# Buffer offsets at multiples of 64 bytes, and 1088 tokens in pieces of 368, 368 and 352

**Trace summary.** The page is one execution under the profiler, slowest core; times in us unless marked ns, Lnnn a source line. Parts: engine busy times, 40 slices in busy tenths (PEclk is TensorE's granted clock), DMA queues, the critical chain, the costliest instruction groups (busy, mean ns, idle before and its releaser), DMA issues.

```text
span 598.8 us, 9052 instructions
## 1 busy us (share of the span) xinstructions
PE 581.2 (97%) x3650; PEld 531.2 (89%) x3650; DVE 251.9 (42%) x470; ACT 213.6 (36%) x566; POOL 147.3 (25%) x147
## 2 busy tenths in 40 slices
PE   2999999999999999999999999999999999999996
PEld 2999999999888888889998989989999998888874
DVE  4753216600555555530046757624513435132323
ACT  3343123131555455542264546334423315021011
POOL 3410021231353344241213132106522221010001
PEclk9999999999999999999999999999999999999999
DMA  8430007121110110112112111121112324134131
GB/s 317 130 122 28 1 3 252 62 81 41 36 35 2 36 37 1 35 38 77 36 36 72 54 54 45 47 105 37 42 65 71 102 76 131 45 134 148 70 124 53
DMA packets 23089, 43.08 MB, mean 72 GB/s; under 512 B 2996, under 2 KB 14516, under 8 KB 22904
## 3 DMA queue, kind: packets, MB, share of 16 engines
q1 hardware_dynamic: 23048, 42.51, 21.1%
HBM read 35.47 MB, written 8.01 MB: 73 GB/s over the span
## 4 chain that ended last, share of the span: by engine, by line
PE 96%; DVE 2%; DMA 1%; ACT 0%; SPq 0%; issue 0%; DVEq 0%; POOLq 0%; POOL 0%; ACTq 0%
PE ps L511 51%; PE ps L450 8%; PE ps L452 8%; PE ps L451 8%; PE ps L559 3%; PE ps L597 3%; PE ps L579 2%; PE ps L666 1%; PE ps L700 1%; PE ps L470 1%; PE ps L644 1%; PE ps L678 1%; DMA g_pre_b<-in_g_pre 1%; PE ps L668 1%; PE ps L454 1%; PE ps L455 1%
## 5 line engine op out<-in xcount | busy, mean ns | idle before, releaser
L511 PE MATMUL ps<-x_hl,w_hi 128*128 128x364 f32 (+1 forms) x1200 | 302.6, 332 | 0.5 <-ACT qaT L851 0.5
L511 PEld LDWEIGHTS ps<-x_hl,w_hi 128*128 128x128 f32 x1200 | 210.9, 188 | 8.7 <-issue 7.0
L511 PE MATMUL ps<-x_hl,w_lo 128*128 128x364 f32 (+1 forms) x600 | 197.9, 330 | 0.0
L511 PEld LDWEIGHTS ps<-x_hl,w_lo 128*128 128x128 f32 x600 | 112.8, 188 | 0.1
L306 POOL TENSOR_TENSOR w_lo<-w_raw,w_hi 128x1024 fp32r<-128x1024 f32 x14 | 35.1, 2509 | 88.3 <-ACT w_hi L828 88.3
L899 ACT ACTIVATE prob<-prob,nmx 128x256 f32<-128x256 f32 (+1 forms) x64 | 30.9, 484 | 51.4 <-DVE sd L1195 51.4
L1473 POOL TENSOR_TENSOR prob<-prob,rden 128x1024 f32<-128x1024 f32 (+1 forms) x16 | 28.7, 1791 | 73.3 <-DVE rden L1201 73.3
L450 PE MATMUL ps<-wt_hi,x_hl 128*128 128x324 f32 x128 | 41.7, 326 | 2.2 <-DVE x_hl L1066 1.4
L452 PE MATMUL ps<-wt_hi,x_hl 128*128 128x324 f32 x128 | 40.5, 317 | 0.0
L451 PE MATMUL ps<-wt_lo,x_hl 128*128 128x324 f32 x128 | 40.4, 316 | 0.0
L1523 POOL TENSOR_TENSOR qmT<-qmT,sg 128x364 f32<-128x364 f32 (+1 forms) x24 | 25.0, 1040 | 58.8 <-DVE sg L1376 36.9
(11 more groups left out here) (226 smaller groups left out, 884.0 us busy)
## 6 DMA issues: line engine op xcount, KB each, us to landing
w_raw<-in_w_in_tiles SPq DMA_DIRECT2D x25, 512.0 KB, 3.5
x_raw<-in_x_prompt SPq DMA_DIRECT2D x8, 512.0 KB, 4.2
w_raw<-in_w_out_tiles SPq DMA_DIRECT2D x8, 512.0 KB, 3.3
x_res<-in_x_prompt SPq DMA_DIRECT2D x8, 512.0 KB, 4.2
out_y_prompt<-y_out SPq DMA_DIRECT2D x7, 512.0 KB, 2.9
wt_raw<-in_w_tok SPq DMA_DIRECT2D x4, 648.0 KB, 10.1
Cs<-in_state_C SPq DMA_DIRECT2D x8, 256.0 KB, 2.9
out_C_sample<-Cs SPq DMA_DIRECT2D x8, 256.0 KB, 2.3
```

Of the source, the lines that this page charges most:

```text
L511: last = mm(ps[:, 6 + sub % 2, 0:w], wt, xt, start=(at_ == 0), stop=(at_ == 23))
```

**Old kernel.**

- measured time, median of 3 runs: 600.6 us (600.44 to 600.89)
- span of the profiled execution: 598.8 us
- PE busy: 581.2 us (97%), 3650 matmuls
- PE weight loads busy: 531.2 us (89%)
- DVE, ACT, POOL busy: 251.9, 213.6, 147.3 us
- L511 matmuls (1800) in the chain that ended last: 51% of the span
- L450, L451, L452 in that chain: 8% each
- mean granted TensorE clock: 0.998

**Reference program.**

```python
xn = _rms(x, g_pre)
proj = xn @ w_in
qa, ka, va, za, qm, km, vm, om, zm, ig, fg = jnp.split(proj, SPLIT_POINTS, axis=-1)
att, wk, wv = attend(qa, ka, va, sinks)          # window 128, 8 query heads, 2 kv heads of 64
a_out = att * jax.nn.silu(za)
h, C, n, m = _mlstm(qm, km * (M_HEAD_DIM ** -0.5), vm, i_pre, logf, C0, n0, m0)   # 4 heads of 128
h = _rms(h, g_mh)
m_out = jax.nn.sigmoid(om) * h * jax.nn.silu(zm)
y = jnp.concatenate([a_out, m_out], axis=-1) @ w_out
return x + _rms(y, g_post), (wk, wv, C, n, m)
```

**Change tried.** The allocator of the nine buffers rounds each size up to a multiple of 64 bytes where it rounded to 32. The base, 16512, is 258 times 64. Of the sizes only that of `E`, 4 * 9 * 4 * 129 = 18576 bytes, comes out otherwise: 18592 before, 18624 after. So `D`, `C`, `F` and `GI` began 32 bytes past a multiple of 64 before and begin on one after; `A`, `H`, `K`, `B` and `E` stay where they were.

The pieces of 364, 364 and 360 tokens, which began at tokens 0, 364 and 728, become 368, 368 and 352, at 0, 368 and 736. The sum of the columns is still 1088. The buffer `sg` grows with the widest piece.

```diff
-SUBS = [(0, 364), (364, 364), (728, 360)]
+SUBS = [(0, 368), (368, 368), (736, 352)]
...
     for name, size in sizes:
         at[name] = off
-        off += (size + 31) // 32 * 32
+        off += (size + 63) // 64 * 64
     end = off
...
-    sg = sb("sg", [P, 2, 364], F32, Fr + 32768 + 8 * T)
-    assert Fr + 32768 + 8 * T + 8 * 364 <= end
+    sg = sb("sg", [P, 2, 368], F32, Fr + 32768 + 8 * T)
+    assert Fr + 32768 + 8 * T + 8 * 368 <= end
```

**Effect.** About level: a run takes 0.41% less time than it did.

The changed kernel took 598.2 us (597.73 to 598.47 in 5 runs) against 600.69 us (600.44 to 600.89) for the kernel before beside it. The ratio is 0.9959 with a 95% interval of 0.9947 to 0.9971, so it is 2.5 us or 0.4% faster; the forecast was 5.1 us. The profiled execution's span is 596.7 us where it was 598.8.

What follows compares the result with a forecast made beforehand. The prediction took TensorE, by the distance between matmul starts, to bound the kernel. Projection 3.0 us and output projection 1.6 us make 4.6, plus about half a microsecond for other operands: 600.6 - 5.1 = 595.5 us, range 593.5 to 598.8.

Steps and rivals of the forecast that it cites:

- what bounds the kernel: Whole kernel: TensorE bounds it, the chain of waits being 96% PE, so the distance between matmul starts counts.
- one tile: Projection: aligned matmuls cost their columns plus 32 cycles, so a tile goes from 11.96 to 11.84 us.
- 25 tiles: Projection: the saving of a tile, taken over all twenty-five tiles, gives 3.0 us.
- the output projection: Attention half: with wah on a multiple of 64 bytes, 208 matmuls save 7.9 ns each, 1.6 us.
- other operands: Attention and mLSTM operands in D, C, F and GI: aligned too, about half a microsecond allowed without a row.
- The rival named ahead: Projection and wah: columns plus fixed cost and other engines' traffic, no gain, perhaps 601.5 us; within 0.2% had chance 0.10.
- the token-major products: Products the prediction left unchanged, with no saving counted for them.

**Why the prediction had the direction and twice the gain.**

Here wah and wbh are the high parts of the output projection's weights, for the attention half and the mLSTM half. A price is the distance from one matmul's start to the next, in cycles at 2.4 GHz.

**The main cause of the gain.** The gain comes from the new token pieces in the projection and from nothing else. With the pieces alone the kernel took 597.89 us against 601.16 (ratio 0.9949, 0.9934 to 0.9964); with the buffers alone moved to multiples of 64 bytes it took 600.81 against 600.71 (ratio 1.0005, 0.9996 to 1.0015). In the traces the projection's 1800 matmuls take 306.4 us from start to start before and 304.1 after, of a whole gain of 2.5 us. Within a tile it is the third piece that pays. In tiles with nothing between their pieces, 360 columns at token 728 cost 399.8 cycles a matmul, 40 over their number, and 352 columns at token 736 cost 380.3, 28 over. The two wider pieces cost 1.6 and 6.3 cycles more than before. Together, 1197.6 cycles became 1186.0.

**Right: what bounds the kernel.** The prediction took the distance between matmul starts on TensorE as the one thing that counts. The page bears it out: PE is busy 97% of the span before and after, and the sum of changed distances, 2.36 us, less a start that came 0.23 us later, gives the 2.1 us between the spans.

**Right in size, wrong in reason: one tile.** It forecast that a tile of the projection would go from 11.96 to 11.84 us; in an undisturbed one it went to 11.86. But its reason was that matmuls on multiples of 64 bytes cost their columns plus 32 cycles. They do not. After the change the excesses are 33, 37 and 28. With 32 bytes added to the address of the tokens and of the weights alike, so that no start was on such a multiple, every price in the projection stayed within 0.1 cycle. With pieces of 360, 360 and 368, the 360 that starts 32 bytes past a multiple was the cheaper of the two (391.9 cycles against 395.3). The three excesses sum to 98, near the 3 x 32 that was forecast. They sum to 98 with every start moved off such a multiple too, and to 99.5 with pieces of 360, 360 and 368. It was the split of before that stood out, with 109.6. So the size was right by luck.

**Mis-sized: 25 tiles.** 3.0 us were forecast from 25 tiles at the full step; L511 gave 2.3. The last eight tiles, which run undisturbed, gave 0.92 us (95.64 to 94.72), as the step says (8 x 0.12). The twelve tiles that attention and the mLSTM interleave with gave 0.9 us (252.9 to 252.0) where 12 x 0.12 = 1.4 were due, 1.1 us with the pieces alone changed, and the first five gave 0.4 of 0.6. Where other matmuls stand between those of a piece, less of the step is left; why is not shown.

**Wrong: the output projection.** This is the step that failed. 1.6 us were forecast from wah's matmuls falling from 234.6 ns to wbh's 226.7, since wah began 32 bytes past a multiple of 64 and wbh on one. They fell by about 1 ns, to 233.5, which is 0.16 us in all, and the half with wbh gave back 0.1. The two halves differ in more than that start: they take another stationary operand at another distance. One pair of numbers had been given one cause, with nothing that varied that cause alone.

**Wrong, and small: other operands.** Half a microsecond was allowed for the attention and mLSTM operands in the moved buffers, with no row. It was nothing: all matmuls outside the projection, the output projection and the token-major products take 115.8 us from start to start before and after. The mean times of the two main attention products did not move either (393 ns for the probabilities by the values, 402 for the keys by the queries).

**The rival named ahead was half right.** It said that the distances come from columns plus a fixed cost and from the other engines' traffic on the same memory, so that equal columns give equal time and wah's matmuls stay at 234.6 ns. wah's matmuls did nearly stay, at 233.5. But equal sums of columns did not give equal times. Three other splits of the same 1088 columns (368, 368, 352; 360, 360, 368; 352, 384, 352) took 0.9949, 0.9959 and 0.9962 of the time before. Nor does the other engines' traffic show: in the last eight tiles of the kernel before, matmuls that ran while VectorE was busy cost 399.9, 398.4 and 400.4 cycles in the three pieces, and those that ran while it was idle 399.0, 398.1 and 400.0. ScalarE and GpSimd, busy or idle, make 1.2 cycles at most.

**What does set the price, as far as it is shown.** It depends on the operands' addresses, on where a piece starts, and on something more, likely carried over from what ran before; moving both operands together by 32 bytes changed nothing, moving one by 64 did. With the projection's weights 64 bytes further from the tokens, and the pieces of before untouched, the three prices went from 399.5, 398.3 and 399.8 cycles to 403.1, 393.1 and 394.9. In that same run the first piece cost 405.3 cycles in some tiles and 399.8 in others whose operands had the very same addresses. With wbh 64 bytes further from its stationary operand, its half went from 226.7 ns a matmul to between 229 and 233. Since each weight load takes 188 ns, more than the 166 ns between starts, the load of the next weights always runs beside the stream of the present columns, and the effect may arise there. That is argued, not shown.

The Trainium skill's page "TensorE: Matmul & The Clock Gate", section "Back-to-back issue gap", says that the spacing in a stream of load and matmul pairs is set by both operations; the run with the weights 64 bytes further agrees in so far as moving the loaded operand alone changed the spacing of the second piece from 398.3 to 393.1 cycles. Its section "Step-by-step: what each phase is for" says that TensorE has two independent read ports to SBUF, so that "Loading the next tile's weights doesn't steal SBUF read bandwidth from the running matmul." The run with moved weights neither bears this out nor refutes it: matmuls of the same shape changed price by about 5 cycles in 400, and by 6 ns in the output projection, when only addresses changed, but no run shows whether load and stream meet in SBUF or elsewhere.

The Trainium skill's page "SBUF — State Buffer", section "Specifications (TRN2)", gives SBUF lines of 16 bytes. All starts and ends of pieces and all buffers here, before and after, are at multiples of 16 bytes. By that, rounding buffers to 64 changes nothing; the run with the moved buffers alone agrees (ratio 1.0005).

**Open.** Which distances are cheap is not known: a rule in the distance (its remainder by 64, 128 or more) was not found, and wah at three distances from a_hl (53376, 53408 and 53440 bytes) cost 557 to 562 cycles, never the 544 to 545 of wbh. Both operands were moved together by 32 bytes and one against the other by 64; one alone by 32, or both by 64, was not tried. So a part of the address of one operand alone is not excluded. Nor does the distance fix the price alone. With pieces of 352, 384 and 352, wbh and its stationary operand did not move, yet the last two stretches with wbh, 12 matmuls each, cost 555 and 552 cycles a matmul where they cost 547 before. What else sets it, and whether it carries over from one matmul or stage to the next, is open.

**Right: the token-major products.** They were left out of the sum, and their 416 matmuls take 65.6 us from start to start before and after, though their weights lie in the moved buffers.

**What to carry to other kernels.**

When TensorE's matmuls stream back to back, read the distance between starts for each piece separately, down to equal shapes at different offsets: they differed by 1 to 3% here, and a split of the same columns with other starts is a cheap thing to try, 0.4 to 0.5% here for three different splits. Do not derive an alignment rule from two groups that differ in more than the alignment; shift one operand and shift both before building on it. Round numbers of bytes or of columns earned nothing by themselves.

**What was not expected of the hardware.**

- A matmul of 364 columns costs 393 to 403 cycles on average, depending on the piece's place and on 64 bytes more between weights and tokens.
- Equal addresses do not make equal prices: with the weights 64 bytes further, the first piece of a tile cost 405.3 cycles a matmul in the 5th and 13th tile and 399.8 in the 19th and 21st, with every operand in the same place.
- The excess comes in repeating patterns. In the third piece before the change the distances go 166, 167, 167, 166, 167 ns and again in one tile, and 165, 167, 162, 170, 169 ns in the next, in both five matmuls in about 833 ns or 2000 cycles. With pieces of 360, 360 and 368 the second piece goes 163, 164, 162, 164 ns or nearly so, 392 cycles on average.
- 352 columns at token 736 cost 28 cycles over their number, less than the 32 of the 512-column matmuls with wbh. So 32 is no floor.
